# Moving the norm gains, the logarithm tile and the inputs of the last FFN to other SBUF addresses

## What was changed

`gains` (the norm gains, three rows of 32 columns) no longer has a tile of its own but lies in the spare columns of three rows of `u_room`. `lnv` (the logarithm of a mean square, between two ScalarE activations) no longer lies over the scratch region but has its own tile. The padding before `u_room` and before `mix_hi` goes, since both now fall on the wanted remainder. The view of the last sub-layer's input begins 64 bytes into its rows in place of 192 (with 192 it would reach into the spare columns), and the last hidden view begins 64 bytes in, in place of 128. `ident`, `ones`, `masks` and all tiles of the scratch region move by 576 bytes. No instruction, wait or order changes.

```diff
--- before.py
+++ after.py
@@ -49,8 +49,8 @@
 ROW = 320
 SPARE = 288
 PLACE = 64
-U_AT = (0, 0, 0, 0, 0, 192)
-HID_AT = (0, 0, 0, 128)
+U_AT = (0, 0, 0, 0, 0, 64)
+HID_AT = (0, 0, 0, 64)
 FAR = 32
 LN_HALF = float(np.log(0.5))
 LN_QSCALE = float(-0.5 * np.log(128.0))
@@ -181,8 +181,6 @@
         w_hi = sb("w_hi", [NW, RAW], F32R)
         ss = sb("ss", [T])
         rstd = sb("rstd", [2, T])
-        gains = sb("gains", [3, 4 * KD])
-        place[0] += (PLACE - place[0]) % 256
         u_place = place[0]
         assert u_place % 256 == PLACE
         u_room = sb("u_room", [2, KD, ROW], F32R)
@@ -198,9 +196,10 @@
         spare = at("spare", [P, 2 * KD, ROW], F32, u_place)[:, :, SPARE:ROW]
         hT = sb("hT", [KD, T])
         yT = sb("yT", [KD, T])
+        lnv = sb("lnv", [T])
         ident = sb("ident", [P])
         ones = sb("ones", [P])
-        w_ba = spare[:, 0:KD, :]
+        w_ba, gains = spare[:, 0:KD, :], spare[:, KD:KD + 3, :]
         small = [spare[:, KD + 3 + n // 2, n % 2 * 16:n % 2 * 16 + 3 * HG] for n in range(8)]
         singles = spare[:, 2 * KD - 1, :]
         group_sum, head_of, dt4, alog4, out_norm = (singles[:, c0:c0 + n] for c0, n in
@@ -210,7 +209,6 @@
         convw = sb("convw", [4 * 12])
 
         scratch = place[0]
-        lnv = at("lnv", [P, T], F32, scratch + (HG + 1) * TP * 4)
         gates = sb("gates", [2, 2, T])
         prod = sb("prod", [2, 2, T])
         y_sq = at("y_sq", [P, 2, 2, T], F32, scratch)
@@ -271,9 +269,9 @@
         R = sb("R", [9, P])
         ba_f = at("ba_f", [P, T], F32, r_place)
         off_diag = at("off_diag", [P, 8, P], F32, r_place)
-        mix_place = rv_place + (PLACE - rv_place) % 256
-        mix_hi = at("mix_hi", [P, HR, ROW], F32R, mix_place)[:, :, 0:T]
-        mix_lo = at("mix_lo", [P, HR, ROW], F32R, mix_place + HR * ROW * 4)[:, :, 0:T]
+        assert rv_place % 256 == PLACE
+        mix_hi = at("mix_hi", [P, HR, ROW], F32R, rv_place)[:, :, 0:T]
+        mix_lo = at("mix_lo", [P, HR, ROW], F32R, rv_place + HR * ROW * 4)[:, :, 0:T]
         blk_x = sb("blk_x", [9, BK])
         pp_place = r_place - 4 * 9 * P * 4
         blk_a = at("blk_a", [NBK, BKW], F32, pp_place)
@@ -1744,7 +1742,7 @@
                                                          ALU.mult, ALU.add).then_inc(s_otok, 1)
 
             dve.wait_ge(s_gT, 1)
-            dve.tensor_copy(gains[:, :, :], ps[:, 0, 0:12 * KD].rearrange("p (r c) -> p r c", c=32)).then_inc(s_gains, 1)
+            dve.tensor_copy(gains, ps[:, 0, 0:12 * KD].rearrange("p (r c) -> p r c", c=32)).then_inc(s_gains, 1)
             for g in range(2):
                 dve.wait_ge(s_xT, g + 1)
                 dve.tensor_copy(hT[:, 4 * g:4 * g + 4, N_META:N_META + P],
```

## The computation

```python
def rms_norm(x, g):
    return x * rsqrt(mean(x * x, axis=-1) + 1e-6) * g

def swiglu(x, w_gate, w_up, w_down):
    return (jax.nn.silu(x @ w_gate) * (x @ w_up)) @ w_down
...
    h = jnp.concatenate([meta, x], axis=1)          # 16 meta tokens + 256 tokens, D_MODEL 1024
    for i in range(DEPTH):                          # DEPTH 2, D_FF 2816, all fp32
        g = norm_gains[i]
        y = swiglu(rms_norm(h, g[0]), ffn_w_gate[i, 0], ffn_w_up[i, 0], ffn_w_down[i, 0])
        h = h + 0.5 * rms_norm(y, g[1])
        u = rms_norm(h, g[2])
        y = mixer_ab(...) if i % 2 == 0 else mixer_cd(...)   # u @ w_in, heads, mixed @ w_out
        h = h + rms_norm(y, g[3])
        y = swiglu(rms_norm(h, g[4]), ffn_w_gate[i, 1], ffn_w_up[i, 1], ffn_w_down[i, 1])
        h = h + 0.5 * rms_norm(y, g[5])
    return h[:, N_META:]
```

## Where the time went without the edit

| | before |
|---|---|
| median of 3 runs | 1085.81 us (1085.05 to 1085.94) |
| the profiled execution's own time | 1085.81 us |
| its span in the profile | 1084.0 us |
| TensorE (PE) busy | 1070.7 us, 99% |
| VectorE (DVE) busy | 703.6 us, 65% |
| ScalarE (ACT) busy | 544.4 us, 50% |
| chain of waits | PE 88%, DVE 7%, ACT 2%, issue 1%, DMA 1% |
| granted TensorE clock | 0.999 of 2.4 GHz |
| DMA | 180.02 MB, 166 GB/s mean |

### Profiler output for the unedited kernel

One profiled execution on the slowest core, in us unless ns is written; L12 is line 12 of the kernel. 1 busy time (PEld: TensorE's weight loads), 2 busy tenths in 40 slices (PEclk: granted clock), 3 DMA queues, 4 the chain that ended last, 5 costly groups with the idle time before them and its releaser, 6 DMA issues.

```text
span 1084.0 us, 19370 instructions
## 1 busy us (share of the span) xinstructions
PE 1070.7 (99%) x8599; PEld 1041.0 (96%) x8599; DVE 703.6 (65%) x770; ACT 544.4 (50%) x635; POOL 1.6 (0%) x13
## 2 busy tenths in 40 slices
PE   9999999999999999999999999999999999999997
PEld 8999999999999999999999999999999899999986
DVE  6755654488997777665547665564478867766552
ACT  5644343467555755433545634344465766544441
POOL 0000000000000000000000000000000000000000
PEclk9999999999999999999999999999999999999999
DMA  9656556957751445555563655555643344666451
GB/s 316 196 186 188 185 173 162 163 111 196 146 167 47 154 137 177 187 165 179 173 188 121 203 186 177 164 180 180 195 141 117 117 132 160 193 194 213 161 175 40
DMA packets 173072, 180.02 MB, mean 166 GB/s; under 512 B 7508, under 2 KB 165804, under 8 KB 172988
## 3 DMA queue, kind: packets, MB, share of 16 engines
q1 hardware_dynamic: 172668, 177.66, 54.2%
q10 hardware_dynamic: 320, 1.11, 0.3%
HBM read 177.05 MB, written 1.71 MB: 165 GB/s over the span
## 4 chain that ended last, share of the span: by engine, by line
PE 88%; DVE 7%; ACT 2%; issue 1%; DMA 1%; SPq 0%; DVEq 0%; POOL 0%; ACTq 0%; POOLq 0%
PE ps L1816 23%; PE ps L1817 23%; PE ps L1818 23%; PE ps L1922 5%; PE ps L1905 2%; PE ps L1907 2%; PE ps L1906 2%; PE ps L1889 1%; PE ps L1850 1%; PE ps L1853 1%; PE ps L2047 1%; PE ps L1854 1%; DVE hT L1244 1%; DMA a_dram<-dN 1%; DVE w_lo L1195 1%
## 5 line engine op out<-in xcount | busy, mean ns | idle before, releaser
L1816 PE MATMUL ps<-u,w_hi 128*128 128x272 f32 (+1 forms) x1648 | 472.5, 287 | 1.8 <-DVE w_lo L1195 1.5
L1818 PE MATMUL ps<-u,w_hi 128*128 128x272 f32 (+1 forms) x1648 | 468.7, 284 | 0.0
L1817 PE MATMUL ps<-u,w_lo 128*128 128x272 f32 x1296 | 371.5, 287 | 0.0
L1195 DVE TENSOR_TENSOR w_lo<-raw,w_hi 128x2048 fp32r<-128x2048 f32 (+1 forms) x129 | 285.6, 2237 | 78.7 <-ACT w_hi L733 78.7
L1816 PEld LDWEIGHTS ps<-u,w_hi 128*128 128x128 f32 x1648 | 310.2, 188 | 3.9 <-ACT yT L862 1.1
L1818 PEld LDWEIGHTS ps<-u,w_hi 128*128 128x128 f32 x1648 | 310.2, 188 | 0.0
L733 ACT ACTIVATE w_hi<-raw 128x2048 fp32r<-128x2048 f32 (+1 forms) x129 | 240.1, 1871 | 124.7 <-PE ps L1818 122.9
L1817 PEld LDWEIGHTS ps<-u,w_lo 128*128 128x128 f32 x1296 | 244.2, 188 | 0.3
L1817 PE MATMUL ps<-hid,w_lo 128*128 128x272 f32 x528 | 151.3, 287 | 0.0
L1816 PE MATMUL ps<-hid,w_hi 128*128 128x272 f32 x528 | 151.3, 287 | 0.0
L1818 PE MATMUL ps<-hid,w_hi 128*128 128x272 f32 x528 | 151.3, 287 | 0.0
(11 more groups left out here) (353 smaller groups left out, 1181.1 us busy)
## 6 DMA issues: line engine op xcount, KB each, us to landing
raw<-ffn_w_up SPq DMA_DIRECT2D x33, 1024.0 KB, 5.3
raw<-ffn_w_gate SPq DMA_DIRECT2D x32, 1024.0 KB, 5.4
raw<-ffn_w_down SPq DMA_DIRECT2D x24, 896.0 KB, 4.9
raw<-ab_w_in SPq DMA_DIRECT2D x16, 1024.0 KB, 14.3
raw<-ffn_w_down SPq DMA_DIRECT2D x12, 1024.0 KB, 5.2
raw_far<-ffn_w_gate SPq DMA_DIRECT2D x11, 1024.0 KB, 5.1
raw_far<-ffn_w_up SPq DMA_DIRECT2D x11, 1024.0 KB, 5.2
raw<-cd_w_in SPq DMA_DIRECT2D x9, 1024.0 KB, 5.4
```

The costliest lines, as they stand in the source:

```text
L1195: dve.tensor_tensor(dst, src, w_hi[:, n % NW, 0:rows(n) * CB].bitcast(F32), ALU.subtract)\
L1816: pe.matmul(o, wh, rhs_hi[:, kk, tok], start=first and kk == 0, stop=False)
L1817: pe.matmul(o, wl, rhs_hi[:, kk, tok], start=False, stop=False)
L1818: ins = pe.matmul(o, wh, rhs_lo[:, kk, tok], start=False, stop=last and kk == rows(n) - 1)
```

## On the chip

Change in run time: +0.52%.

The changed kernel takes 1091.76 us (median of 4 runs, 1091.02 to 1092.56), the kernel before 1085.88 us in the same rounds. The ratio is 1.0052, 95% interval 1.0038 to 1.0067: slower by about 5.9 us, which is 0.5%. The span of the profiled execution goes from 1084.0 to 1089.4 us, the granted clock is 0.999 in both. Instructions and bytes are the same.

The account below looks back on a forecast made before the run. TensorE was taken to bound the kernel, on 88% of the chain of waits. 1085.8 + 0.8 for the stationary hidden tiles + 0.4 for the seams and small fp32 matmuls = 1087.0 us, range 1083.0 to 1091.5.

Parts of the forecast that it names:

- The move of the 256-column moving operands from 64 to 192: Last FFN and second mixer's output projection, 1248 matmuls: five 256-byte lines crossed from either start, so zero cost.
- The small fp32 operands, moved by 64 bytes,: Small fp32 matmuls of both mixers: 0.4 us more, together with the layer seams.
- The strongest way to a slower end: Start at 192 costs 3 ns on each of 1248 and 264 matmuls: 4.5 us, giving 1090.3 us; chance of slower 0.38.
- No change that counts: Whole kernel: the predicted verdict at 1087.0 us; chance of same 0.47.
- The stationary hidden tiles of the last down projection, moved from 0 to 192: 264 matmuls of 512 columns: three 256-byte lines touched, not two, at an assumed 3 ns each, 0.8 us more.
- VectorE and ScalarE cost nothing: Both engines have slack, 8 to 14 us busy of 20, so their accesses cost nothing except at layer seams.

## Looking back

### Why the prediction was wrong

**The main cause.** In the last gate and up projections the stream of float32r matmuls with 256 moving columns has two stable rhythms when its moving operand starts 192 bytes past a multiple of 256: 113.3 and 118.9 ns per matmul. The fp32 norm sum, which cuts into the stream once, at about 909 us, leaves it in the slower one if the sum's own operands have been moved as the change moves them, and nothing brings it back: 935 matmuls x 5.5 ns = 5.1 of the 5.9 us. That it takes both was shown by runs of each alone: with only the start at 192 the kernel took 1086.2 us, with only the 64 bytes of padding ahead of `ident`, `ones` and the scratch tiles 1085.7 us, with both 1090.6 us (before: 1085.6 and 1085.7 us in the same lots). With the sum done in float32r in the changed kernel it took 1086.2 us. Why the engine has two rhythms, and how the place of the sum's operands acts on them, stays open.

**The move of the 256-column moving operands from 64 to 192 was put at nothing,** since their 1024 bytes cross five 256-byte lines from either start. This is the step that failed: the term measured 5.1 us. It rested on an assumption that each matmul's cost follows from the lines that its own operands cross. It doesn't: the output projection of the last mixer reads from the same starts as the slow stage, and of the seven kernels traced with the start at 192 five ran it at 113.3 ns (90 or 91 matmuls in 10 us) and two at 118.9 (86 and 87). One of these two has the changed kernel's own code up to there.

**The small fp32 operands, moved by 64 bytes,** were given 0.4 us together with the seams between the layers. No such cost shows: the traces reach the norm sum at 909.6 us before and 909.2 after. The sum is two of 8599 records, and its own length didn't change: 0.62 us for its records before and after. But it is what sets the rhythm of the 935 behind it. The prediction looked at what moved operands cost themselves and not at what they do to the stream.

**The strongest way to a slower end** named the start at 192 with 3 ns on each of 1248 matmuls and on each of 264, 4.5 us. It had the place and the sign; the size was 5.5 ns on 935 and 2.3 ns on 264, and the mechanism was another, so that its 1090.3 us came within 1.5 us of the result is luck. The time, 1091.76 us, is just above the range (1091.5 us). "No change that counts" holds for a change of 0.5%, but by the size of the effect and not by the reason given.

**The stationary hidden tiles of the last down projection, moved from 0 to 192, "0.8 us" at an assumed 3 ns each,** were about right in size: that projection went from 228.9 to 231.2 ns per matmul, 0.6 us, and with this view alone put back the changed kernel took 1091.0 us, its down projection at 228.9 ns again. That the cause is one more 256-byte line was only argued; no run varied the start further.

**VectorE and ScalarE cost nothing:** right. In the slow stretch they are busy 12.8 and 7.5 of 20 us, less than before. The new places of `gains` and `lnv` do nothing that shows: with only the start at 192 and the 64 bytes of padding the kernel took 1090.6 us and already has the full 5.1 us; with both new places besides, and the hidden view as before, it took 1091.0 us.

**How the traces could have told.** The kernel before already shows the slower rhythm: behind its norm sum the steps are 114, 124, 117, 119, 117, 120, 118 ns before 113 returns. The prediction read means over a stage and not the steps behind a break, where the risk was to be seen.

For matmuls back to back the Trainium skill has a rule, on the page "TensorE: Matmul & The Clock Gate", section "Wait — 56ns, not 53.3ns?": from one start to the next a matmul at the full clock takes its N columns over 2.4 GHz plus about 2.5 ns. By it 256 columns would step by 109.2 ns (an estimate from that page). The traces, where each matmul has its own weight load, have 113.3 or 118.9 ns at a granted clock of 1.00, so they don't agree, and the measurement decides. The same page of the Trainium skill says in "Architectural detail: the array is 16× 32×32, not 1× 128×128" that "MATMUL can begin before LDWEIGHTS completes". The traces agree on the overlap: nearly every weight load of this stage lasts 187 or 188 ns, starts about 3 ns behind the start of a matmul and runs across the next one's start. Whether these loads have to do with the two rhythms, no run shows.

### What to carry to other kernels

Moving tiles can change the time of a kernel without changing one instruction, so compare the step from start to start, stage by stage, and first behind each instruction of another kind that cuts into a long stream. A pace that differs between two stretches of the same instructions with the same addresses is a state, not a cost per instruction; look for what set it, and test by repeating the break or removing it. Where SBUF placement is changed in such a kernel, look at the operands of the odd matmuls as well as at those of the stream; here the loss came only when both had moved.

### What the runs showed of the hardware

- A stream of float32r matmuls (128x128 stationary, 256 columns moving, start 192 bytes past a multiple of 256) has two stable rhythms, 113.3 and 118.9 ns, at a granted clock of 1.00. The slower one repeats every six matmuls: five steps of 117 to 119 ns and one of 124 or 125.
- Two kernels alike in code and addresses up to the output projection ran its 190 matmuls in different rhythms, 113.3 and 118.9 ns.
- With the start at 64 the slower rhythm died out within eight steps each time: behind ten of ten fp32 sums in one execution, and behind the one sum with its operands moved.
- With the start at 192, and `ones` and `h_sq` at 128 and 64, each fp32 sum toggled the rhythm, ten times in a row in one execution. With `ones` at 64 (and `h_sq` at 0 or 64) the one sum left the faster rhythm in place after at most six slower steps.
- An fp32 matmul of 272 columns in this stream leaves two records and costs 0.46 us of TensorE's time, about four times the 113 ns that 272 columns take at 2.4 GHz (an estimate from the granted clock of 1.00).
- Stationary tiles of 128 fp32 columns starting at 192 in place of 0, under 512 moving columns: 231.2 for 228.9 ns.
